# Output ahead of the next scores in the stick-breaking units of a hybrid attention block

### Which function is being tuned?

```python
def _layer(x, ...):
    proj = _rmsnorm(x, norm_g) @ w_in          # split in 15 parts
    y_a = merge(_swa_attention(q_a, k_a, v_a, sinks)) * silu(za)
    y_b = rmsnorm(_mlstm(q_m, k_m, v_m, i_pre, f_pre)) * sigmoid(om) * silu(zm)
    y_c = merge(_stick_breaking(q_s, k_s, v_s)) * silu(zs)
    return x + concatenate([y_a, y_b, y_c]) @ w_out

def _stick_breaking(q, k, v):                   # per head and block of 128 queries
    z = einsum('qd,kd->qk', q_blk, k) * d ** -0.5
    before = key_pos[None, :] < q_pos[:, None]
    u = where(before, log_sigmoid(-z), 0.0)
    rem = cumsum(u, reverse=True) - u
    a = where(before, exp(log_sigmoid(z) + rem), 0.0)
    return einsum('qk,kd->qd', a, v)
```

### What does the change do?

In the loop over the units TensorE's stream holds, after the transposes of unit u, the output of unit u - 1 and then the scores of unit u + 2. Before, the scores came first and the output second. All else is the same.

```diff
                 scores(1)
                 for u in range(UNITS):
                     turn(u)
-                    scores(u + 2)
                     if u:
                         output(u - 1)
+                    scores(u + 2)
                     if u in SCORES:
                         window_scores(SCORES[u])
                     if u in M_SCORES:
```

### What does the profiler show before the change?

The page is one execution under the profiler, slowest core; times in us unless marked ns, Lnnn a source line. Parts: engine busy times, 40 slices in busy tenths (PEclk is TensorE's granted clock), DMA queues, the critical chain, the costliest instruction groups (busy, mean ns, idle before and its releaser), DMA issues. The chain is left out here.

```text
span 926.7 us, 15051 instructions; the slowest of 8 cores (913.3 to 926.7 us)
## 1 busy us (share of the span) xinstructions
PE 860.7 (93%) x6318; PEld 791.0 (85%) x6318; DVE 537.5 (58%) x724; ACT 367.6 (40%) x528; POOL 63.5 (7%) x95
## 2 busy tenths in 40 slices
PE   3988999999999999999999899999867999989698
PEld 2888999999999999999998788889765777767487
DVE  3756865567555765568541664310455987988541
ACT  3533423434334434334221533521412674586420
POOL 1200000000000000000000000000050211010000
PEclk8999999999999999999999889999896999999889
DMA  6332334332541325423351523450687921310431
GB/s 196 127 114 70 110 118 146 96 110 91 150 146 69 112 95 171 119 95 92 115 148 48 158 65 116 134 181 1 193 267 187 250 77 52 88 62 2 146 118 54
DMA packets 67645, 108.59 MB, mean 117 GB/s; under 512 B 10165, under 2 KB 50234, under 8 KB 64634
## 3 DMA queue, kind: packets, MB, share of 16 engines
q1 hardware_dynamic: 67578, 107.63, 37.6%
HBM read 71.64 MB, written 32.57 MB: 112 GB/s over the span
## 5 line engine op out<-in xcount | busy, mean ns | idle before, releaser
L429 PE MATMUL a_chan_ps<-a_h_hi,a_wc_hi 128*128 128x256 f32 x640 | 186.9, 292 | 7.4 <-DVE a_h_lo L170 7.3
L430 PE MATMUL a_chan_ps<-a_h_lo,a_wc_hi 128*128 128x256 f32 x640 | 182.4, 285 | 0.0
L431 PE MATMUL a_chan_ps<-a_h_hi,a_wc_lo 128*128 128x256 f32 x640 | 182.4, 285 | 0.0
L443 PE MATMUL a_tok_ps<-a_wt_hi,a_h_hi 128*128 128x264 f32 (+1 forms) x512 | 158.7, 310 | 2.0 <-ACT a_tok L398 1.6
L445 PE MATMUL a_tok_ps<-a_wt_hi,a_h_lo 128*128 128x264 f32 (+1 forms) x512 | 158.2, 309 | 0.0
L444 PE MATMUL a_tok_ps<-a_wt_lo,a_h_hi 128*128 128x264 f32 (+1 forms) x512 | 158.1, 309 | 0.0
L429 PEld LDWEIGHTS a_chan_ps<-a_h_hi,a_wc_hi 128*128 128x128 f32 x640 | 124.0, 194 | 8.5 <-issue 7.7
L430 PEld LDWEIGHTS a_chan_ps<-a_h_lo,a_wc_hi 128*128 128x128 f32 x640 | 124.1, 194 | 0.4
L431 PEld LDWEIGHTS a_chan_ps<-a_h_hi,a_wc_lo 128*128 128x128 f32 x640 | 124.1, 194 | 0.0
L443 PEld LDWEIGHTS a_tok_ps<-a_wt_hi,a_h_hi 128*128 128x128 f32 x512 | 96.3, 188 | 2.8 <-ACT a_tok L398 1.8
L444 PEld LDWEIGHTS a_tok_ps<-a_wt_lo,a_h_hi 128*128 128x128 f32 x512 | 96.4, 188 | 0.0
(11 more groups left out here) (244 smaller groups left out, 1410.8 us busy)
## 6 DMA issues: line engine op xcount, KB each, us to landing
a_xt<-in_x_view SPq DMA_DIRECT2D x15, 1024.0 KB, 5.3
b_w_raw<-in_w_own SPq DMA_DIRECT2D x20, 512.0 KB, 3.9
i_k_space<-ks SPq DMA_DIRECT2D x32, 256.0 KB, 4.3
tok<-a_tok SPq DMA_DIRECT2D x16, 388.0 KB, 4.3
km<-a_km_tok SPq DMA_DIRECT2D x16, 384.0 KB, 4.6
r_v<-tok SPq DMA_DIRECT2D x3, 1552.0 KB, 16.4
r_km<-km SPq DMA_DIRECT2D x3, 1536.0 KB, 11.3
ks<-a_ks_hi SPq DMA_DIRECT2D x16, 256.0 KB, 2.5
```

The source lines that it names most:

```text
L429: nc.tensor.matmul(out, wc_hi[:, i, k, :], hi[:, k, :], start=(k == 0), stop=False)
L430: nc.tensor.matmul(out, wc_hi[:, i, k, :], lo[:, k, :], start=False, stop=False)
L431: mm = nc.tensor.matmul(out, wc_lo[:, i, k, :], hi[:, k, :], start=False, stop=(k == KC - 1))
L443: nc.tensor.matmul(out, hi[:, k, t], wt_hi[half][:, k, :], start=(k == 0), stop=False)
```

### How fast was the old version?

| | before |
|---|---|
| median of 3 runs | 927.16 us (926.95 to 927.45) |
| the profiled execution's own time | 928.45 us |
| its span (slowest of 8 cores) | 926.7 us; the cores 913.3 to 926.7 us |
| granted TensorE clock, mean by core | 0.965 to 0.968 |
| PE busy | 860.7 us, 93% |
| DVE busy | 537.5 us, 58% |
| ACT busy | 367.6 us, 40% |

### Faster or slower?

New time over old: 1.0045, so close to no change.

| | before | after |
|---|---|---|
| median | 927.45 us (5 runs) | 931.10 us (5 runs, 930.13 to 933.03) |
| ratio after / before | | 1.0045, 95% interval 1.0029 to 1.0061 |
| span of the profiled execution | 926.7 us (core 3) | 929.3 us (core 5) |
| from the first unit's scans to the last unit's, slowest four cores | 150.3 to 152.4 us | 154.4 to 154.6 us |

The change made the kernel slower by 0.45%, about 4 us; 9.8 us were forecast (937 against 927.16).

A forecast was written before the change was run, and what follows sets the result against it. The prediction took TensorE, busy 145 of the stage's 156 us, as close to the bound. It added 6.3 us for 18 plain units and 3.3 us for the other 22, 9.6 us in all, to reach 937 us, range 931 to 945.

The forecast's parts named there:

- the one that was named: In the 40-unit loop, scores and sigmoid come 1.02 us later behind the output, delaying the scan and the transposes awaiting it.
- a margin of 0.32 us: Two-unit loop: scan ends 858.08, transposes due 858.40; 1.02 us delay leaves 0.70 per two units, period 2.95 to 3.30.
- 18 plain units: About 18 of the 40 units, without window or mLSTM work on TensorE, pay 0.35 us each: 6.3 us.
- the other 22 units: Units already longer, extra work covering most of the delay; estimated at 0.15 us each: 3.3 us.
- The strongest way to the other side: VectorE, busy 128 of 156 us, paces most units and hides the later sigmoid; time stays 927; within 0.2%, chance 0.06.
- the 9.6 us forecast: Predicted loss over the stage's 40 units: 6.3 us plus 3.3 us, which makes 937 us.

### Why was the prediction right in direction and too large?

The stage of the change works through 40 units. In each, TensorE makes scores, ScalarE their sigmoid, VectorE a scan, and TensorE transposes and output products; the scores run two units ahead. The main cause of the measured loss, 3.8 us of 927, is the one that was named: putting the output between a unit's transposes and the next scores delays those scores, their sigmoid and their scan, and the transposes two units on wait for that scan. In the last three units the period went from 2.95 to between 3.27 and 3.37 us. With the 40 units alone, without the window attention and mLSTM work beside them, the same swap cost 12.2 us; with the scores three units ahead instead of two it cost 1.3 us, with intervals that overlap. Point by point:

- **That TensorE fills a plain unit (one without window or mLSTM work on TensorE) of 2.95 us and that a margin of 0.32 us absorbs part of 1.02 us of delay, leaving 0.35 us a unit.** Right where nothing else runs: 0.32 to 0.42 us in the last three units, 0.31 us on average with the units alone. The margin was 0.26 us rather than 0.32, as the transposes start 0.06 us after the scan's end.
- **That 18 plain units pay 0.35 us each, 6.3 us.** This is the step that failed. Without the fall of the clock told below they paid 2.4 us in sum, and 0.9 us with it (18 units after the first one, core 3 before against core 5 after, the slowest core of each). What sorts the units is not whether TensorE has side work but whether VectorE is ready for the sigmoid when it comes. In units 4, 6, 10, 20 to 22 and 28 VectorE came to the scan straight from other work, and the loss was at most 0.01 us. In units 2, 25 and 34 it waited as long for the sigmoid as before (1.9, 3.5 and 0.4 us). Units 8, 23, 24, 35 and 37 to 39 paid 0.15 to 0.8 us each.
- **That the other 22 units pay 0.15 us each, 3.3 us.** The sum came to 3.3 us by luck, and only on this pair of cores: units 3, 7, 15, 30 and 33 paid 0.4 to 0.9 us each, unit 17 gave 1.0 us back, and most paid nothing.
- **What was not seen: a wait that the output carries.** At the change of head pairs the output waits for VectorE to read the first pair's sums. It now does so ahead of the scores, TensorE stood 1.78 us, and unit 23 took 3.52 us instead of 2.70. The Trainium skill, PSUM — Partial Sum Buffer, section Engine vs sequencer instructions, says that matmuls start and complete in program order; by that rule an output that isn't free to run holds the scores behind it, and the trace agrees with the 1.78 us.
- **What was not seen: falls of TensorE's clock that were there before and not after.** Before the change the granted clock was 0.63 between 804 and 808 us on core 3, so partly at 1.2 GHz, and unit 24 took 4.47 us there; on core 5 of the same execution the clock was still at 2.4 GHz (granted 1.00) and the unit took 2.93 us. Core 5 lost the clock later, granted 0.50 from 812 to 816 us, and cores 0 and 6 lost it at both places. After the change none of the four slowest cores lost it. On core 3 this gave back 1.54 us: at full clock the stage would have lost 5.7 us and not 4.1. On the other three the estimate is 5.5 to 5.9 us. This part is read from one trace of each kernel; no run isolated it, and whether the change had a part in it is open.

The strongest way to the other side, that VectorE sets the pace in most units and hides the later sigmoid, was half of the truth: it hid the delay in most units, but not in all.

The sum corrected, for core 3 before against core 5 after: 2.42 us for the plain units and 3.25 us for the others, less 1.54 us of clock, 4.13 us. The kernel lost 3.8 us by medians. That the two are so near is partly luck: the stage of the four slowest cores lost 3.1 us on average, that of all eight 4.6 us. Of the 5.5 us between the 9.6 us forecast and these 4.1, about 3.9 us are the plain units and 1.5 us the clock.

### What carries over to other kernels?

When work is moved on one engine between a consumer and the next producer of a software pipeline, write down the loop that closes over the lookahead and divide its length by the number of units ahead: here 6.63 us over two units bound (3.3 us a unit, TensorE's own work being 2.95), and over three, with one more buffer, the plain unit took 2.95 us again and 1.3 us of the kernel's 3.8 us of loss were left. Then take the price only for units where the next engine is idle, or about to be, when the delayed result comes; read that unit by unit from when the result was ready and when it was used, and not from where the moving engine has side work. Idle times alone are not enough: unit 15 had none before the change, but its sigmoid came only 0.29 us ahead of its scan, and it paid 0.78 us. Look too at what the moved work itself may wait for.

With a third buffer for the sigmoids and the scores three units ahead the kernel took 924.16 us with the scores first and 925.4 us with the output first, against 927.0 us for the kernel before. The Trainium skill, Perfetto Trace Analysis, section Optimization Strategy, says that a gap that repeats on the engine that should be saturated can mean too few buffers. The gaps of 0.26 and 0.36 us ahead of the transposes, gone with the third buffer and the deeper lookahead, agree.

### What did the hardware show that was not expected?

TensorE's clock made cores of one execution differ inside identical code. Before the change core 3 waited 1.23 us for a scan and then ran its transposes in 1.97 us; core 5 waited the same 1.23 us at the same point and ran them in 1.09 us, and lost the clock some 7 us later, at a point of the code where core 3 kept it. After the change core 5 was busy for 2.27 of the 4 us from 800 to 804 us, less than the 2.39 us of core 3 before, and kept the clock (granted 1.00 up to 869 us), while cores 3, 4 and 7 of the same execution lost it in this part of the stage (core 3: granted 0.68 from 796 to 800 us, unit 23 in 4.27 us). So a single stretch's busy share did not tell whether the clock would fall. What the falls cost a core before the change, 1.5 to 3.3 us by the same estimate, is of the size of the whole measured effect: against the 154.4 us of core 5 after the change, the stage of the eight cores before took 149.6 to 152.4 us, a loss of 2 to 5 us by the core that is chosen.
